# Hybrid attention and delta-rule block on eight cores: head 1's first four own weight pieces taken in earlier, its block inverse one slot later

## The edit

In head 1 the first four own pieces (16 to 19 over all heads) were loaded at slot 11 and split into hi and lo parts together at slot 14. Now they are loaded at slot 60 of head 0 and split one in each of slots 0 to 3 of head 1. Loads are issued by `own_ahead(m, slot, 3)` on the DMA queue's engine, splits by `own_ahead(m, slot, 0)` on ScalarE and on GpSimd. The other own pieces and the other heads stay as they were. The four steps of head 1's block inverse, slots 28 to 31 before, are at slots 29 to 32.

```diff
@@ delta_steps @@
             if m == 1:
                 table, scan = {4: (0,), 5: (1, 101), ... 20: (15,),
-                               28: (18,), 29: (19,), 30: (20,), 31: (21,)}, 34
+                               29: (18,), 30: (19,), 31: (20,), 32: (21,)}, 34
@@ own_ahead @@
+        OWN_NEXT = 60
+
         def own_ahead(m, slot, ahead):
 
             k = slot - KT + ahead
+            if m == 0 and ahead and slot == OWN_NEXT:
+                return range(KT, KT + OWN_RING)
+            if m == 1 and not ahead and slot < OWN_RING:
+                return (slot,)
+            if m == 1 and k == -2:
+                return ()
             if k == -2:
                 return range(OWN_RING)
```

## The computation

```python
h = rmsnorm(x, norm_g) * (1.0 + scale) + shift          # x (1, 1024, 2048)
p = h @ w_in                                             # 8216 columns
fq, fk, fv, fz, ff, gq, gk, gv, gz, ga, gb = split_cols(p)
fox_o = forgetting_attention(fq, fk, fv, ff, ...) * silu(fz)
...
# gated DeltaNet, per head: short causal conv and silu on q, k, v, then in chunks
M = jnp.where(strict, einsum('bhncd,bhnsd->bhncs', kb, k) * decay, 0.0)
sol = triangular_solve(M + eye, rhs, lower=True, unit_diagonal=True)
... # scan over chunks with a 128 x 128 state
gdn_o = rmsnorm(o, norm_g) * silu(gz)
x = x + gate * (concatenate([fox_o, gdn_o]) @ w_out)
return rmsnorm(x, final_g)
```

## Baseline

| | |
|---|---|
| time, median of 3 runs | 1328.11 us |
| the three runs | 1330.17, 1328.11, 1208.91 us |
| profiled execution, time | 1211.08 us |
| profiled execution, span of the slowest core (core 1) | 1209.3 us |
| spans of the 8 cores | 1195.3 to 1209.3 us |
| TensorE matmul busy | 1128.9 us, 93% |
| VectorE, ScalarE, GpSimd busy | 64%, 42%, 33% |
| mean granted clock of TensorE, 8 cores | 0.976 to 0.983 |
| HBM traffic | 129 GB/s over the span |

### Profiler output for the unedited kernel

The page is one execution under the profiler, slowest core; times in us unless marked ns, Lnnn a source line. Parts: engine busy times, 40 slices in busy tenths (PEclk is TensorE's granted clock), DMA queues, the critical chain, the costliest instruction groups (busy, mean ns, idle before and its releaser), DMA issues.

```text
span 1209.3 us, 16287 instructions; the slowest of 8 cores (1195.3 to 1209.3 us)
## 1 busy us (share of the span) xinstructions
PE 1128.9 (93%) x5974; PEld 937.5 (78%) x5974; DVE 769.6 (64%) x1958; ACT 508.6 (42%) x898; POOL 397.3 (33%) x301
## 2 busy tenths in 40 slices
PE   6778899999989999999999999999999999998884
PEld 4757677878867888788888887888888888887673
DVE  2697977956956783569365935594348524862567
ACT  5685665344322433333244324423434332522644
POOL 0022126313621246114531453126312531244342
PEclk9988999999989999999999999999999999998898
DMA  8999814112434136312642255224211521156584
GB/s 264 334 345 326 290 53 129 41 45 78 134 91 123 45 103 184 106 53 86 178 128 53 79 160 154 53 63 139 62 52 44 149 62 53 44 120 171 156 265 175
DMA packets 59745, 156.96 MB, mean 130 GB/s; under 512 B 7161, under 2 KB 7161, under 8 KB 54161
## 3 DMA queue, kind: packets, MB, share of 16 engines
q1 hardware_dynamic: 59666, 155.92, 43.1%
HBM read 154.77 MB, written 1.12 MB: 129 GB/s over the span
## 4 chain that ended last, share of the span: by engine, by line
PE 70%; DVE 15%; DMA 8%; ACT 3%; issue 2%; POOL 1%; SPq 0%; DVEq 0%; ACTq 0%
PE ps L745 46%; PE ps L807 5%; DVE ada L1345 4%; DMA ada<-in_w_mod 3%; PE ps L964 2%; DMA wo_raw<-in_w_out 2%; DMA mixed<-in_w_gate 2%; PE ps L946 1%; DVE small L1556 1%; DMA raw<-in_w_begin 1%; PE ps L931 1%; DVE lo_hi L1358 1%; PE ps L888 1%; PE ps L803 1%; DVE a_col L1351 1%
## 5 line engine op out<-in xcount | busy, mean ns | idle before, releaser
L745 PE MATMUL ps<-lo_hi 128*128 128x512 f32 x3168 | 805.0, 402 | 25.0 <-DVE lo_hi L1358 20.6
L745 PEld LDWEIGHTS ps<-lo_hi 128*128 128x128 f32 x3168 | 582.9, 190 | 150.5 <-issue 40.2
L663 POOL TENSOR_TENSOR lo_hi<-raw,lo_hi 128x512 fp32r<-128x512 f32 x116 | 152.2, 1312 | 466.3 <-ACT lo_hi L1056 466.1
L668 POOL TENSOR_TENSOR lo_hi<-raw,lo_hi 128x512 fp32r<-128x512 f32 x128 | 172.0, 1357 | 152.0 <-ACT lo_hi L1066 151.4
L1066 ACT ACTIVATE lo_hi<-raw 128x512 fp32r<-128x512 f32 x128 | 79.7, 629 | 155.3 <-DMA raw<-in_w_own 154.1
L1172 ACT ACTIVATE small<-ps 128x128 f32<-128x128 f32 x64 | 17.7, 277 | 196.8 <-PE ps L888 196.7
L1056 ACT ACTIVATE lo_hi<-raw 128x512 fp32r<-128x512 f32 x116 | 72.4, 624 | 65.0 <-DMA raw<-in_w_main 64.9
L807 PE MATMUL ps<-lo_hi 128*128 128x384 f32 x384 | 96.3, 360 | 0.0
L1556 DVE TENSOR_TENSOR small<-g_nt,small 128x24 f32<-128x24 f32 (+28 forms) x406 | 89.5, 257 | 1.0
L1345 DVE SCALAR_TENSOR_TENSOR ada<-ada,c_all 128x2048 f32<-128x2048 f32 x32 | 74.3, 2341 | 16.4 <-DMA ada<-in_w_mod 16.4
L1562 DVE TENSOR_TENSOR small<-small 128x24 f32<-128x24 f32 (+28 forms) x406 | 81.5, 237 | 1.0
(11 more groups left out here) (268 smaller groups left out, 1483.2 us busy)
## 6 DMA issues: line engine op xcount, KB each, us to landing
ada<-in_w_mod SPq DMA_DIRECT2D x32, 1024.0 KB, 16.3
raw<-in_w_own SPq DMA_DIRECT2D x128, 256.0 KB, 3.7
raw<-in_w_main SPq DMA_DIRECT2D x116, 256.0 KB, 2.9
mixed<-in_w_gate SPq DMA_DIRECT2D x64, 256.0 KB, 3.4
wo_raw<-in_w_out SPq DMA_DIRECT2D x32, 512.0 KB, 8.6
x_rows<-in_x_all SPq DMA_DIRECT2D x8, 1024.0 KB, 20.5
rows_bc<-rows_scratch SPq DMA_DIRECT2D x15, 512.0 KB, 6.2
raw<-in_w_begin SPq DMA_DIRECT2D x8, 512.0 KB, 16.8
```

The costliest lines, as they stand in the source:

```text
L663: pool.tensor_tensor(wr_lo[:, i % W_RING, :, :], w_raw[:, i % W_RING, :, :], wr_hi[:, i % W_RING, :, :].bitcast(F32), ALU.subtract).then_i ...
L668: pool.tensor_tensor(own_lo[:, own_place(o), :], own_raw[:, own_place(o), :], own_hi[:, own_place(o), :].bitcast(F32), ALU.subtract).then_ ...
L745: mm = pe.matmul(half(to, g), w, half(h[:, kt, :], g), start=(kt == 0 and n == 0), stop=(kt == KT - 1 and n == 2))
```

## A guess before measuring

TensorE was taken to bound the kernel nearly everywhere. The stall's 8.6 us, less 0.4 for wait left and 0.6 for disturbed VectorE, gave 7.6 us, from 1211 to about 1203 us, range 1196 to 1209.

## On the chip

New time over old: 0.9981, so close to no change.

The changed kernel took 1205.11 us in the median of 11 runs, the one before 1207.66 us in 11 runs. The ratio is 0.9981 with a 95% interval of 0.9973 to 0.9990: 0.2% faster, about 2.3 us, and clear of noise. The profiled execution took 1205.61 us.

What follows compares the result with a forecast made beforehand.

Steps and rivals of the forecast that it cites:

- the inverse of head 1 waits for VectorE's copy, and all of that wait is on the path: End of head 1's slot 28: TensorE's block inverse waits 5.50 us for VectorE's last copy into `g_u`, all on the path.
- the price of the whole stall: At head 1's block inverse: 5.50 us of wait plus 3.1 us lost to the lower clock behind it, together 8.6 us.
- a slot of 2.15 us now stands ahead of the wait: Head 1, before the block inverse: one more slot with an own step, 2.15 us of projection work, precedes the wait.
- the moved splits bring the copy 3 us forward: VectorE's solve in head 1: two steps save 1 us each, the copy and transpose before them about 1 us.
- The term that was mis-sized: Slots 0 to 3 of head 1: 0.6 us taken off for moved splits disturbing VectorE, which still has idle time there.
- strongest way to the other side: Splits in slots 0 to 3 delay the solve 5.51 us; wait stays, second of some 2 us, 1213 us; no own chance.
- the clock would then stay up: Behind head 1's inverse: with at most a few tenths of wait, the clock stays up; 3.1 us were lost there.
- The sum: Whole kernel: 8.6 us less 1.0 is 7.6 us gained, from 1211 us to about 1203 us.

## Review

### Why the prediction was right in its direction and too large in its size

The main cause of the measured gain is the later slot of the block inverse. With that half of the change alone the kernel took 1205.13 us, ratio 0.9975 (0.9953 to 0.9998); with the moved pieces alone 1207.74 us, ratio 1.0006 (0.9993 to 1.0019); with both 1205.11 us, ratio 0.9981 (0.9973 to 0.9990).

- **That the inverse of head 1 waits for VectorE's copy, and all of that wait is on the path.** Right. The wait was 6.6 us in the median of the cores (5.50 on the one read), and 4.0 us after. A variant that has no such wait at all (the same change with the four splits put into the last slots of head 0) began the scan 9.2 us earlier and took 1199.01 us, ratio 0.9937: 7.6 us under before by that ratio, which is near the 8.6 us that the prediction gave as the price of the whole stall.
- **That a slot of 2.15 us now stands ahead of the wait.** Right: the inverse starts 57.3 us after head 0's last product instead of 57.2, with one slot more done, and the scan behind it 2.9 us earlier.
- **That the moved splits bring the copy 3 us forward.** This is the step that failed. The last copy started 56.6 us after head 0's last product, before 56.7. The gain that the prediction counted was real: the solve took 29.6 us instead of 32.3 (medians of the cores), and a copy ahead of it 0.7 instead of 1.7. The term that was mis-sized is its price, put at 0.6 us because VectorE has idle time in slots 0 to 3. The decay arguments and two tiny instructions before them took 2.5 us more beside the splits, and ScalarE's hi parts delayed the convolution by 0.5 us, so that the arguments were done 3.1 us later and the solve, even with its shorter copy, was prepared 1.6 us later. At the end the first of the four copies began 0.9 us earlier, but they met other splits of GpSimd and took 2.8 us in the median instead of 2.3 (left alone they take 1.2), and the last one, for which TensorE waits, won next to nothing. The prediction named the delay as its strongest way to the other side, but as all or nothing. It came true in part, and cancelled this term alone.
- **That the clock would then stay up.** Failed with it: behind a wait of 3.98 us there were 4.58 us at a granted clock of 0.63. Only the variant without the wait held 1.00 on all cores; with the wait cut to 1.6 us the mean over the next 10 us was still 0.80 to 0.88.
- **The sum.** 7.6 us were forecast, 2.3 came by the ratio and 2.6 by the medians. That the time of 1203 us lies some 2 us from the measured one is in part luck: it was counted from the profiled execution of 1211.08 us, which is 3.4 us above the median of the kernel before. Counted from that median it would have been 1200 us, 5 us off.

That GpSimd's splits slow VectorE is shown by the traces side by side, and that their place decides the gain by two runs: with the same four splits in slots 60 to 63 of head 0 the solve was done 9.0 us earlier than in the full change and the kernel took 1199.01 us; with GpSimd held back during the copies the wait fell from 4.0 to 1.6 us and the ratio to 0.9959 (0.9941 to 0.9977). The Trainium skill, page "SBUF — State Buffer", section "Who interferes with whom", says that a VectorE instruction with two SBUF inputs contends with a GpSimd instruction that reads SBUF, and that one with at most one SBUF input, outside the modes that use both ports, does not. The traces agree: the decay arguments, with two SBUF inputs, went from 2.19 to 4.27 us beside the splits, while the convolution taps, with one input in PSUM and one in SBUF, took 3.92 us beside one split and beside four. The copies into `g_u` have one SBUF input and took up to 4.6 us beside the splits instead of 1.23; whether they ran in such a mode no run here shows.

What stays open: what ScalarE's part in the delay costs in time was not tried apart. It makes the moved hi parts around the convolution's first copy, and the traces give it 0.5 of the 3.1 us by which the decay arguments are late.

### What to carry to other kernels

When work is moved off a chain's stretch, look at what the same engines do in the stretch that it lands in: here the same four instructions were worth nothing in slots 0 to 3 and some 5 us four slots earlier, where VectorE was busy for 4.0 of 13 us and its short instructions (0.35 us) took no longer beside them. A chain of many small instructions beside another engine's fixed schedule is worth starting early, since a head start also spares it collisions later: here one of 2.6 us became 9.0. And a wait that one delay ends can be shortened from the other side at once: moving the waiting step one slot back brought the scan 2.4 us forward with the chain as it was. That holds as long as the wait is longer than the slot.

### What the runs showed of the hardware

- Four VectorE copies of 32 x 256 floats take 1.23 us alone and up to 4.6 us beside GpSimd subtractions of 128 x 512, each 1.3 us. A tiny step of the solve took 0.19 us alone and 1.21 us beside them.
- The same chain of small VectorE instructions took 32.3 us from preparation to end before, 29.6 us after and 23.1 us when it was prepared 2.6 us earlier (medians of the cores), with nothing changed in it: about 1 us more for each split of 1.3 us that GpSimd began beside it.
- TensorE behind a wait of 7.21 us ran 5.34 us at a granted clock of 0.52, behind one of 3.98 us 4.58 us at 0.63, and at 1.00 where it had no wait. Behind one of 1.57 us (core 2 of the kernel with the copies left alone) it still stood at 0.50, the lower level of 1.2 GHz, for 2 us, and was at 1.00 again 6 us after the wait had ended; behind one of 1.18 us (core 4 before) it did not fall.
